# Decode attention: second group's key pages in a buffer of their own, its values in the first group's key buffer

## The chip, the cores and the metric

The kernel runs on one core of a Trainium2 chip. The metric is the device time of one execution in microseconds (us); several executions are taken and their median is compared. The core has five engines with queues of their own: TensorE (PE; PEld is its weight load), VectorE (DVE), ScalarE (ACT), GpSimd (POOL) and SyncE (SP). Transfers between the device's memory and the on-chip memory are started by instructions on SP, ACT or POOL and run on 16 DMA engines.

## The reference, cut to what matters

One layer of a hybrid decoder is computed for a prompt of 1024 tokens and for 8 sequences of 4 new tokens each, which have 1024 tokens in a paged cache. What the change touches is the selected-block and window attention of the 8 sequences:

```python
past_rows = cache_sel[layer, phys[..., None], in_page, :, g_ix]      # pages by page_table
rows = jnp.where((idx < n_past_blk)[..., None, None, None], past_rows, new_rows)
o_s = _sel_attend(qg, rows, idx, t, slopes)       # softmax over the selected blocks
kw = jnp.concatenate([cache_win, kv_win], axis=1) # 512 window rows and the new ones
o_w = _win_attend(qg, kw, kpos, t, slopes)
o = _combine(gg, o_c, o_s, o_w)                   # gated sum of compressed, selected, window
```

There are 8 query heads in 2 key/value groups, heads of 64; a page has 128 tokens, each sequence 8 pages. Of the 16 past blocks all but one are selected, so the kernel computes scores against all 8 pages and drops the weakest block by a large negative number. All numbers are float32.

## The kernel before, in words

The stages run one after the other, each in a block of its own, with all engines meeting at its end: input and modulation, projections, compression of keys and values, prompt attention (`stage_prompt_attention`), decode attention (`stage_sample_attention`), then the gated delta rule and the output. Within a block each engine runs its own list of instructions in the order written; semaphores (`wait_ge`, `then_inc`) order them between engines. A DMA adds 16 to its semaphore when it has landed.

Decode attention treats the 8 sequences as two groups of four (`for G in range(NG)`). For a group TensorE computes, in this order: the gate row (L484), scores against compressed keys and the new tokens (L486 to L488), then in one go scores against the 8 key pages of each sequence and its 512 window keys (L496: 12 products of 128x32 by 128x512 for a group, four sequences side by side in the array). Then VectorE, ScalarE and TensorE pass the softmaxes and their transposes to and fro: transpose of the compressed probabilities (L500), compressed values and importance (L503 to L506), masks, maxima and exponentials (L603 to L610 on VectorE, L549 and L551 on ScalarE), transposes of the probabilities (L511 to L520), copied out by ScalarE (L558). Last come the value products with the 8 value pages (L529), the new tokens (L531, L536) and the window values (L534), which VectorE weighs and adds (L626, L628) and multiplies into the output.

What the products read lies in four buffers: `kS` and `vS` with the 32 key and 32 value pages of a group (64 KB a page), `kW` and `vW` with its window keys and values (1 MB each). There is one of each, so both groups use the same ones in turn.

The loads are ordered by hand. `load_pages` (its DMA is L196) is a loop that runs on an engine: it reads a page number into a register and issues one DMA for that page. During prompt attention SP runs it for the first group's 32 key pages (`kS`, semaphore `ld_k`) and 32 value pages (`vS`, `ld_v`), then issues the 14 stores of the new cache rows (L733 to L741) and waits for them at the end. In decode attention SP loads two tables (L446, L447) and the first window keys (L452), POOL zeroes and fills the query tile `qs` from `qT` (L460, L464; semaphore `qs_ready`) and loads the first window values (L470). For the second group SP waits until the first group's scores are done (`sel_s`), loads key pages 0 to 15 into `kS`, then the window keys, waits until the first group's value products are done (`o_done`), and loads value pages 0 to 15 into `vS`. POOL does the same beside it: key pages 16 to 31, wait, window values, value pages 16 to 31. TensorE waits for all of a group's key pages and window keys ahead of L496 and for all its value pages and window values ahead of L529.

`T["qT"]` holds the queries, 4 x 1056 numbers per partition. Prompt attention reads it; in decode attention only the copies at L464 do.

Of the kernel before, what the change touches and what calls it, by code (L numbers as in the profile page):

```python
# [7 lines left out]
F32 = mybir.dt.float32  # L8
# [5 lines left out]
P = 128  # L14
# [10 lines left out]
PAGE = 128  # L25
NPAGE = 1024 // PAGE
# [3 lines left out]
WIN = 512  # L30
NG, SG = 2, 4
# [372 lines left out]
def stage_sample_attention(nc, T):  # L404

    HALF = SG * NPAGE // 2
    NK = PAGE * NPAGE
    VG = 18
    with ExitStack() as ctx:
# [2 lines left out]
        qs = sb("qs", [P, NB, 2, NJ, NT])  # L412
        tab = sb("tab", [P, 1840])
        sel = sb("sel", [NS, 2, P])
        kS, vS, ld_k, ld_v = T["kS"], T["vS"], T["ld_k"], T["ld_v"]
        kW = sb("kW", [P, SG, WIN])
        vW = sb("vW", [P, SG, 4, P])
        sc = sb("sc", [P, 63 + 1056 + 544])
        pT = sb("pT", [P, 15, P])
        sm = sb("sm", [P, 64])  # L420
# [8 lines left out]
        oP = ctx.enter_context(nc.psum_tensor("oP", [P, 512], F32))  # L429
        miscP = ctx.enter_context(nc.psum_tensor("miscP", [P, 512], F32))  # L430
        qs_zero, qs_ready, ld_t = sem("qs_zero"), sem("qs_ready"), sem("ld_tab")
        ld_kw, ld_vw, ld_k2, ld_v2 = sem("ld_kw"), sem("ld_vw"), sem("ld_k2"), sem("ld_v2")
        gate_sig, gate_row, cmp_s, sel_s = sem("gate_sig"), sem("gate_row"), sem("cmp_s"), sem("sel_s")
        v, e, pt_ready, pt_out, o_done, imp_p = sem("v"), sem("e"), sem("pt_ready"), sem("pt_out"), sem("o_done"), sem("imp_p")
        dve_step = sem("dve_step2")
# [7 lines left out]
        with nc.Block() as block:  # L443
            @block.sync
            def _(sp):
                sp.dma_start(sel[:], T["in"]["token_sel"]).then_inc(ld_t, 16)  # L446
                sp.dma_start(tab[:], T["in"]["sample_tab"]).then_inc(ld_t, 16)  # L447
                for G in range(NG):
                    if G:
                        sp.wait_ge(sel_s, 1)  # L450
                        load_pages(sp, T, G, 0, HALF, kS, T["in"]["sel_k"], ld_k)
                    sp.dma_start(kW[:], T["in"]["win_k"][G].rearrange("p (b t) -> p b t", b=SG)).then_inc(ld_kw, 16)  # L452
                    if G:
                        sp.wait_ge(o_done, 1)
                        load_pages(sp, T, G, 0, HALF, vS, T["in"]["sel_v"], ld_v)
                sp.wait_ge(ld_t, 32)

            @block.gpsimd
            def _(po):
                po.memset(qs[:], 0.0).then_inc(qs_zero, 1)  # L460
                po.wait_ge(qs_zero, 1)
                for g in range(2):
                    r = slice(g * HD, (g + 1) * HD)
                    po.tensor_copy(qs[r, :, g].rearrange("p b j t -> p j b t"), qTs[r, :, SEQ:TOK].rearrange("p j (b t) -> p j b t", b=NB)).then_inc(qs_ready, 1)  # L464
                for G in range(NG):
                    if G:
                        po.wait_ge(sel_s, 1)
                        load_pages(po, T, G, HALF, HALF, kS, T["in"]["sel_k"], ld_k2)
                        po.wait_ge(o_done, 1)
                    po.dma_start(vW[:], T["in"]["win_v"][G].rearrange("p (b n c) -> p b n c", b=SG, n=4)).then_inc(ld_vw, 16)  # L470
                    if G:
                        load_pages(po, T, G, HALF, HALF, vS, T["in"]["sel_v"], ld_v2)

            @block.tensor
            def _(pe):
                npt = 0
                pe.wait_ge(qs_ready, 2)
                pe.wait_ge(ld_t, 32)
                for G in range(NG):
                    lhs = lambda b: qs[:, G * SG + b].rearrange("p g j t -> p (g j t)")  # L480
                    lhs_all = qs[:, G * SG:(G + 1) * SG].rearrange("p b g j t -> p (b g j t)")

                    pe.wait_ge(gate_sig, 1)
                    pe.matmul(miscP[:, 0:24], sel[:, G, :], gts[:, :]).then_inc(gate_row, 1)  # L484
                    for b in range(SG):
                        pe.matmul(scoreP[32 * b:32 * b + 32, 0, 0:NCMP], lhs(b), kcT[:, G * SG + b, 0:NCMP])  # L486
                    pe.matmul(scoreP[:, 0, 64:96], lhs_all, kvT[:, 0, SEQ:TOK])
                    pe.matmul(scoreP[:, 0, 96:128], lhs_all, kvT[:, 1, SEQ:TOK]).then_inc(cmp_s, 1)  # L488
                    pe.wait_ge(ld_k, 16 * (SG * NPAGE + G * HALF))
                    if G:  # L490
                        pe.wait_ge(ld_k2, 16 * HALF)
                    pe.wait_ge(ld_kw, (G + 1) * 16)
                    for n in range(3):
                        for b in range(SG):
                            keys = kW[:, b, :] if n == 2 else kS[:, b, 4 * n:4 * n + 4, :].rearrange("p n t -> p (n t)")
                            mm = pe.matmul(scoreP[32 * b:32 * b + 32, 1 + n, :], lhs(b), keys)  # L496
                    mm.then_inc(sel_s, 1)

                    pe.wait_ge(v, VG * G + 3)
                    pe.transpose(ptP[0:NCMP, 0, 0:P], sc[:, C:C + NCMP], ident[:]).then_inc(pt_ready, 1)  # L500
                    pe.wait_ge(pt_out, 5 * G + 1)
                    for b in range(SG):
                        pe.matmul(oP[32 * b:32 * b + 32, 0:P], pT[0:NCMP, 0, 32 * b:32 * b + 32], vc[:, G * SG + b, :])  # L503
                    pe.matmul(miscP[:, 32:48], pT[0:NCMP, 0, :], tab[0:NCMP, c_map:c_map + 16]).then_inc(imp_p, 1)
                    pe.wait_ge(v, VG * G + 4)
                    pe.matmul(miscP[:, 64:80], tab[:, c_agg:c_agg + P], imp_r[:]).then_inc(imp_p, 1)  # L506

                    pe.wait_ge(e, 3 * G + 2)
                    for grp in range(2):
                        for n in range(4):  # L510
                            mm = pe.transpose(ptP[:, 1 - grp, n * P:(n + 1) * P], sc[:, S0 + (4 * grp + n) * P:S0 + (4 * grp + n + 1) * P], ident[:])  # L511
                        mm.then_inc(pt_ready, 1)
                    pe.wait_ge(pt_out, 5 * G + 2)
                    pe.wait_ge(e, 3 * G + 3)
                    for n in range(4):
                        mm = pe.transpose(ptP[:, 1, n * P:(n + 1) * P], sc[:, W0 + n * P:W0 + (n + 1) * P], ident[:])
                    mm.then_inc(pt_ready, 1)
                    pe.wait_ge(pt_out, 5 * G + 3)
                    pe.transpose(ptP[0:NS, 0, 0:P], sc[:, S1:S1 + NS], ident[:])
                    pe.transpose(ptP[0:NS, 0, P:2 * P], sc[:, W1:W1 + NS], ident[:]).then_inc(pt_ready, 1)  # L520
                    pe.wait_ge(pt_out, 5 * G + 5)
                    pe.wait_ge(ld_v, 16 * (SG * NPAGE + G * HALF))
                    if G:
                        pe.wait_ge(ld_v2, 16 * HALF)
                    pe.wait_ge(ld_vw, (G + 1) * 16)
                    quads = [slice(32 * b, 32 * b + 32) for b in range(SG)]
                    for n in range(8):
                        for b, c in enumerate(quads):
                            pe.matmul(oP[c, P:2 * P], pT[:, 1 + n, c], vS[:, b, n, :], start=(n == 0), stop=False, skip_group_check=True)  # L529
                    for c in quads:  # L530
                        pe.matmul(oP[c, P:2 * P], pT[0:NS, 9, c], kvt[0:NS, QT, 3 * P:4 * P], start=False, stop=True, skip_group_check=True)  # L531
                    for n in range(4):
                        for b, c in enumerate(quads):
                            pe.matmul(oP[c, 2 * P:3 * P], pT[:, 10 + n, c], vW[:, b, n, :], start=(n == 0), stop=False, skip_group_check=True)  # L534
                    for c in quads:
                        mm = pe.matmul(oP[c, 2 * P:3 * P], pT[0:NS, 14, c], kvt[0:NS, QT, 5 * P:6 * P], start=False, stop=True, skip_group_check=True)  # L536
                    mm.then_inc(o_done, 1)
                    pe.wait_ge(v, VG * G + 17)
                    pe.transpose(miscP[:, P:2 * P], oz[:].rearrange("p g d -> p (g d)"), ident[:]).then_inc(o_done, 1)
                    pe.wait_ge(v, VG * G + 18)  # L540
# [101 lines left out]
def stage_prompt_attention(nc, T):  # L642
# [40 lines left out]
    with ExitStack() as ctx:  # L683
# [40 lines left out]
        with nc.Block() as block:  # L724
            @block.sync
            def _(sp):

                load_pages(sp, T, 0, 0, SG * NPAGE, T["kS"], T["in"]["sel_k"], T["ld_k"])
                load_pages(sp, T, 0, 0, SG * NPAGE, T["vS"], T["in"]["sel_v"], T["ld_v"])

                o, sel = T["out"], lambda c: slice(c * 2 * P, (c + 1) * 2 * P)
                rows = lambda ap: ap.rearrange("a b t k g d -> (a b t) (k g d)")
# [1335 lines left out]
def build(nc, ins, outs):  # L2068
    T = {"in": ins, "out": outs}
    with ExitStack() as ctx:  # L2070
# [10 lines left out]
        with ExitStack() as nsa:  # L2081
# [25 lines left out]
            with ExitStack() as part:  # L2107

                T["kS"] = part.enter_context(nc.sbuf_tensor("kS", [P, SG, NPAGE, PAGE], F32))
                T["vS"] = part.enter_context(nc.sbuf_tensor("vS", [P, SG, NPAGE, P], F32))  # L2110
                T["ld_k"], T["ld_v"] = (part.enter_context(nc.semaphore(n)) for n in ("ld_k", "ld_v"))
                stage_prompt_attention(nc, T)
                stage_sample_attention(nc, T)
        stage_gdn_and_output(nc, T)
# [143 lines left out]
```

## Time and profile before

| | us |
|---|---|
| median of 3 runs | 1756.95 |
| lowest and highest run | 1751.79, 1769.64 |
| the profiled execution | 1757.56 |
| its span from first to last instruction | 1755.9 |
| prompt attention within the span | about 324.7 to 571.5 |
| decode attention within the span | 571.8 to 648.9 |

The profile is of one execution. Times in its rows count from the start of the span; "busy" is the time in which an engine's instructions ran, PEclk the share of full speed that TensorE's clock was granted (0.5 is 1.2 GHz, 1.0 is 2.4 GHz). In timelines and lists of waits, what stands in brackets is the idle time of the engine just ahead of the instruction and what ended it.

### The profile page before, as it was taken

The numbers are of one execution on the slowest core, as the hardware profiler recorded it, in microseconds if no ns is written. First come the engines' busy times: TensorE is split into PE (matmuls) and PEld (weight loads), VectorE is DVE, ScalarE is ACT, GpSimd is POOL, SyncE is SP. The second block draws the span as 40 slices with busy tenths as digits, with TensorE's granted clock in tenths as the row PEclk, the third lists the DMA queues.
The fourth block names the chain that finished last, engine by engine and source line by source line (L and its number), as shares of the span: only waits on it lengthen the run. The fifth ranks groups of instructions, "written<-read, shape, count | busy, mean of one in ns | idle before, by whom it ended". The sixth has DMA issues, their size and how long they took to land. (4 is left out here: it accounts for less than half of the span.)

```text
span 1755.9 us, 29917 instructions
## 1 busy us (share of the span) xinstructions
PE 1561.9 (89%) x12182; PEld 1038.7 (59%) x12182; DVE 579.8 (33%) x1400; ACT 412.5 (23%) x984; POOL 221.3 (13%) x330
## 2 busy tenths in 40 slices
PE   4899998999999449999978788876799999999998
PEld 3555667667767226666656666665466666665442
DVE  4211100377766223347404444443531001100233
ACT  2100011376665112122313333332200000000110
POOL 0000000255544210000020111112200000000000
PEclk8999999699999669999979989996699999999999
DMA  9302203213100340100310000000313001100121
GB/s 395 128 0 88 83 23 94 58 46 125 61 2 2 129 138 24 48 25 24 28 37 2 2 2 2 2 2 4 105 51 120 35 35 39 46 23 0 48 72 54
DMA packets 58266, 96.83 MB, mean 55 GB/s; under 512 B 17914, under 2 KB 46106, under 8 KB 53978
## 3 DMA queue, kind: packets, MB, share of 16 engines
q1 hardware_dynamic: 53322, 84.37, 14.5%
q10 hardware_dynamic: 3504, 6.42, 1.1%
q0 software_dynamic: 1312, 4.20, 0.7%
q8 instruction: 97, 1.59, 0.4%
q14 instruction: 31, 0.25, 0.0%
HBM read 86.58 MB, written 12.55 MB: 56 GB/s over the span
## 5 line engine op out<-in xcount | busy, mean ns | idle before, releaser
L180 PE MATMUL ogP<-hT,ow 128*128 128x352 f32 x768 | 232.6, 463 | 10.3 <-DMA oo<-in_w_o 10.3
L180 PE MATMUL gfP<-hT,gw 128*128 128x352 f32 x768 | 234.6, 463 | 5.7 <-DMA gw<-in_w_feat 5.7
L180 PEld LDWEIGHTS ogP<-hT,ow 128*128 128x128 f32 x768 | 147.2, 192 | 94.2 <-DMA oo<-in_w_o 11.9
L180 PEld LDWEIGHTS gfP<-hT,gw 128*128 128x128 f32 x768 | 145.1, 192 | 82.6 <-DMA gw<-in_w_feat 5.9
L902 POOL TENSOR_SCALAR ss<-ss,inv,gates 128x640 f32<-128x640 f32 (+7 forms) x128 | 99.4, 782 | 442.3 <-DVE inv L862 442.3
L180 PE MATMUL featP<-hT,w 128*128 128x352 f32 x384 | 115.5, 460 | 0.0
L242 PE MATMUL tokP<-cmp_place,hT 128*128 128x404 f32 (+1 forms) x288 | 98.0, 503 | 1.2 <-PEq L2103 1.2
L180 PEld LDWEIGHTS featP<-hT,w 128*128 128x128 f32 x384 | 72.2, 190 | 39.2 <-issue 0.7
L815 ACT ACTIVATE ss<-ss,low 128x640 f32<-128x640 f32 (+7 forms) x128 | 92.6, 725 | 7.6 <-DVE low L850 5.6
L1955 ACT ACTIVATE sg<-ogP 128x1056 f32<-128x1056 f32 x16 | 16.8, 1051 | 327.4 <-PE ogP L180 327.4
L772 PE MATMUL tP<-ident,ss 128*128 128x128 f32 (+6 forms) x592 | 84.5, 286 | 2.1 <-DVE ppT L718 2.1
L758 PE MATMUL sP<-zbT,qT 64*128 64x512 f32 (+3 forms) x384 | 77.5, 510 | 4.2 <-DVE low L846 2.3
L242 PEld LDWEIGHTS tokP<-cmp_place,hT 128*128 128x128 f32 (+1 forms) x288 | 52.0, 181 | 47.0 <-issue 9.1
L772 PEld LDWEIGHTS tP<-ident,ss 128*128 128x128 f32 (+6 forms) x592 | 63.6, 140 | 21.3 <-issue 12.9
L784 PE MATMUL poP<-ppT,kvt 128*64 128x128 f32 x1056 | 75.4, 284 | 0.0
L2041 PE MATMUL ogP<-qkv,mT 128*128 128x512 f32 (+1 forms) x160 | 71.0, 602 | 3.2 <-PEq L1873 3.2
L1346 PE MATMUL psT<-ident,x 128*128 128x128 f32 x192 | 40.3, 292 | 34.6 <-ACT xt L1575 34.3
L784 PEld LDWEIGHTS poP<-ppT,kvt 128*64 128x64 f32 x1056 | 57.0, 138 | 14.3 <-issue 13.2
L846 DVE CUSTOM_DVE_ANT_0 ss<-sP,dist 128x128 f32<-128x128 f32 (+7 forms) x96 | 61.5, 666 | 7.9 <-PE sP L758 4.1
L829 ACT ACTIVATE ppT<-tP 128x512 f32<-128x512 f32 (+5 forms) x84 | 44.9, 539 | 77.9 <-PE tP L772 77.6
L1714 DVE TENSOR_TENSOR yy<-psA,lvl 128x256 f32<-128x256 f32 x96 | 37.2, 420 | 72.6 <-PE psA L1361 72.6
L1939 PE MATMUL ooP<-zbT,oo 128*128 128x352 f32 x192 | 58.2, 460 | 0.4 <-DVE zbT L1963 0.4
(381 smaller groups left out, 2033.9 us busy)
## 6 DMA issues: line engine op xcount, KB each, us to landing
xc<-in_w_ada SPq DMA_DIRECT2D x4, 2048.0 KB, 21.4
gw<-in_w_feat SPq DMA_DIRECT2D x7, 1024.0 KB, 4.9
ow<-in_w_gm SPq DMA_DIRECT2D x7, 1024.0 KB, 5.0
xc<-in_cmp_pool SPq DMA_DIRECT2D x48, 128.0 KB, 2.1
hT<-in_xT SPq DMA_DIRECT2D x8, 528.0 KB, 7.3
w<-in_w_feat SPq DMA_DIRECT2D x4, 1024.0 KB, 5.0
qkv<-in_w_out SPq DMA_DIRECT2D x2, 2048.0 KB, 11.8
qkv<-in_x SPq DMA_DIRECT2D x8, 512.0 KB, 3.5
```

Of the source, the lines that this page charges most:

```text
L180: mm = pe.matmul(out[:, b, 0:TB], w[:, k, ft * P:(ft + 1) * P], x[:, k, b * TB:(b + 1) * TB], start=(k == 0), stop=(k == KT - 1))
L242: mm = pe.matmul(tokP[0:m, n % 2, 0:KVH], hT[:, k, t * P:t * P + m], wt[h][:, k, :], start=(k == 0), stop=(k == KT - 1))
L758: last[g] = pe.matmul(sP[g][:, c // 512, 0:m], q(g), kvT[half[g], kind, k0 + c:k0 + c + m])
L772: mm = pe.transpose(tP[0:keys, k % BATCH, (2 * m + g) * P:(2 * m + g + 1) * P], ss[:, u % RING, g, c:c + keys], ident[:])
L784: mm = pe.matmul(oP[half[g], 0:P], v, pT[k % PT_RING][0:keys, 2 * m + g, :], start=(k == base[2 * p] and m == 0), stop=(br == 2), skip_gro ...
L815: e = act.activation(x, x, ACT.Exp, bias=low[:, u % 4, g, 0:1], scale=-1.0, accum_out=sums[:, u % 4, g, 0:1])
L829: copy_out(act, u, k, pt_act, lambda dst, src: act.activation(dst, src, ACT.Copy))
L846: x = dve.tensor_tensor_reduce(out=ss[:, u % RING, g, 0:n], in0=flat[:, 0:n], in1=table, scale=-head_slope(g, j), scalar=GUARD, op0=ALU.ad ...
L902: po.tensor_scalar(x, x, inv[:, u % 4, g, 0:1], gate(1 + kind), ALU.mult, ALU.mult).then_inc(scaled, 1)
L1346: mm = pe.transpose(Tb[:, 0, (2 * a + q) * P:(2 * a + q + 1) * P], x[:, a, q].rearrange("p e n -> p (e n)"), ident[:])
L1939: mm = pe.matmul(oP[:, b, 0:TB], wo[f % 2][:, c, k, :], src[:, k, b * TB:(b + 1) * TB], start=(k == 0), stop=(k == NJ - 1))
L2041: mm = pe.matmul(bank(t)[0:m, c, :], mT[:, k, t * P:t * P + m], wf[:, k, c * 512:(c + 1) * 512], start=(k == 0), stop=(k == KT - 1))
```

## The change

A third page buffer, `kN`, takes the place of `kW` and `vW`, which become two slices of the query tile `qT`. `kN` gets the second group's 32 key pages, loaded by SP during prompt attention behind the first group's pages and ahead of the stores. The second group's value pages go to `kS`, the first group's key buffer, as soon as `sel_s` says that the first scores are done. Since `kW` and `vW` lie in `qT`, their first loads wait for `qs_ready`. For the second group SP now issues the window keys first and then value pages 0 to 15; POOL issues value pages 16 to 31, waits for `o_done`, and issues the window values.

```diff
-        kS, vS, ld_k, ld_v = T["kS"], T["vS"], T["ld_k"], T["ld_v"]
-        kW = sb("kW", [P, SG, WIN])
-        vW = sb("vW", [P, SG, 4, P])
+        ld_k, ld_v, ld_kn = T["ld_k"], T["ld_v"], T["ld_kn"]
+        kSG, vSG = (T["kS"], T["kN"]), (T["vS"], T["kS"])
+        place = T["qT"][:].rearrange("p j t -> p (j t)")
+        kW = place[:, 0:SG * WIN].rearrange("p (b t) -> p b t", b=SG)
+        vW = place[:, SG * WIN:2 * SG * WIN].rearrange("p (b n c) -> p b n c", b=SG, n=4)
...
                 for G in range(NG):
                     if G:
                         sp.wait_ge(sel_s, 1)
-                        load_pages(sp, T, G, 0, HALF, kS, T["in"]["sel_k"], ld_k)
-                    sp.dma_start(kW[:], T["in"]["win_k"][G].rearrange("p (b t) -> p b t", b=SG)).then_inc(ld_kw, 16)
+                    else:
+                        sp.wait_ge(qs_ready, 2)
+                    sp.dma_start(kW, T["in"]["win_k"][G].rearrange("p (b t) -> p b t", b=SG)).then_inc(ld_kw, 16)
                     if G:
-                        sp.wait_ge(o_done, 1)
-                        load_pages(sp, T, G, 0, HALF, vS, T["in"]["sel_v"], ld_v)
+                        load_pages(sp, T, G, 0, HALF, vSG[G], T["in"]["sel_v"], ld_v)
...
                 for G in range(NG):
                     if G:
                         po.wait_ge(sel_s, 1)
-                        load_pages(po, T, G, HALF, HALF, kS, T["in"]["sel_k"], ld_k2)
+                        load_pages(po, T, G, HALF, HALF, vSG[G], T["in"]["sel_v"], ld_v2)
                         po.wait_ge(o_done, 1)
-                    po.dma_start(vW[:], T["in"]["win_v"][G].rearrange("p (b n c) -> p b n c", b=SG, n=4)).then_inc(ld_vw, 16)
-                    if G:
-                        load_pages(po, T, G, HALF, HALF, vS, T["in"]["sel_v"], ld_v2)
+                    else:
+                        po.wait_ge(qs_ready, 2)
+                    po.dma_start(vW, T["in"]["win_v"][G].rearrange("p (b n c) -> p b n c", b=SG, n=4)).then_inc(ld_vw, 16)
...
-                    pe.wait_ge(ld_k, 16 * (SG * NPAGE + G * HALF))
-                    if G:
-                        pe.wait_ge(ld_k2, 16 * HALF)
+                    pe.wait_ge(ld_kn if G else ld_k, 16 * SG * NPAGE)
                     pe.wait_ge(ld_kw, (G + 1) * 16)
...
                 load_pages(sp, T, 0, 0, SG * NPAGE, T["kS"], T["in"]["sel_k"], T["ld_k"])
                 load_pages(sp, T, 0, 0, SG * NPAGE, T["vS"], T["in"]["sel_v"], T["ld_v"])
+                load_pages(sp, T, 1, 0, SG * NPAGE, T["kN"], T["in"]["sel_k"], T["ld_kn"])
...
+                T["kN"] = part.enter_context(nc.sbuf_tensor("kN", [P, SG, NPAGE, PAGE], F32))
```

At L496 and L529 TensorE reads `kSG[G]` and `vSG[G]` instead of `kS` and `vS`.

## Rows read from the trace of the kernel before

**Rows 1.** The page: TensorE's busy time, and its granted clock in 40 slices.
```profile
PE 1561.9 (89%) x12182; PEld 1038.7 (59%) x12182; DVE 579.8 (33%) x1400; ACT 412.5 (23%) x984; POOL 221.3 (13%) x330
...
PEclk8999999699999669999979989996699999999999
```

**Rows 2.** TensorE's waits in decode attention: waited for, us in total, times, longest.
```profile
PE scoreP L496 <- DMA kS<-in_sel_k: 10.3, 1, 10.3
...
PE oP L529 <- DMA vS<-in_sel_v: 5.1, 1, 5.1
```

**Rows 3.** Timeline of SyncE in decode attention: start us, length us, what.
```profile
588.53 22.73 SPq L196 DMA_DIRECT2D kS<-in_sel_k  x16
611.47 0.35 SPq L452 DMA_DIRECT2D kW<-in_win_k  x1
612.80 22.67 SPq L196 DMA_DIRECT2D vS<-in_sel_v  x16
```

**Rows 4.** Timeline of TensorE and VectorE in both groups of decode attention.
```profile
582.10 3.64 PE L496 MATMUL scoreP<-kS,qs 128*32 128x512 f32 x16 [2.79 <-DMA kW<-in_win_k]
...
587.23 0.32 PE L500 MATMUL ptP<-ident,sc 128*63 128x128 f32 x1
...
599.40 2.54 PE L529 MATMUL oP<-vS,pT 128*32 128x128 f32 x64 [0.52 <-ACT pT L558]
...
618.08 3.42 PE L496 MATMUL scoreP<-kS,qs 128*32 128x512 f32 x16 [10.28 <-DMA kS<-in_sel_k]
...
622.29 0.32 PE L500 MATMUL ptP<-ident,sc 128*63 128x128 f32 x1
...
639.08 3.64 PE L529 MATMUL oP<-vS,pT 128*32 128x128 f32 x64 [5.13 <-DMA vS<-in_sel_v]
...
645.66 0.48 DVE L626 TENSOR_SCALAR oz<-oP,sm 128x64 f32<-128x64 f32 x2 [13.24 <-PE oP L536]
```

**Rows 5.** Stretches of decode attention: busy us by engine, granted clock, DMA share, GB/s.
```profile
582.10:587.23 5.13, 5.13 (x25) 1.10 (x25) 0.00 (x0) 0.00 (x0) 0.00 (x0) 0.52 0.00 0
599.40:603.80 4.40, 4.26 (x112) 3.28 (x112) 0.00 (x0) 0.00 (x0) 1.60 (x3) 0.86 0.33 93
606.50:618.05 11.55, 1.29 (x14) 1.03 (x14) 1.44 (x7) 0.44 (x2) 4.27 (x8) 0.54 0.64 203
...
618.08:622.29 4.21, 4.21 (x24) 1.01 (x25) 0.00 (x0) 0.00 (x0) 1.60 (x3) 0.64 0.75 250
639.08:645.66 6.58, 6.44 (x112) 4.92 (x112) 0.00 (x1) 0.00 (x0) 0.00 (x0) 0.55 0.01 2
```

**Rows 6.** GpSimd's timeline; its key issues (ns); landings of value pages, then window values.
```profile
572.20 0.63 POOL L464 COPY qs<-qT 64x128 f32<-64x128 f32 x2
...
612.62 0.54 POOL L470 DMA_DIRECT2D vW<-in_win_v  x1
...
L196 POOL DMA_DIRECT2D kS<-in_sel_k x16: 534/534/550, 589.1 to 612.0; - x16
...
DMA to landing us min/median/max: 1.7/2.0/6.8
...
DMA to landing us min/median/max: 8.8/9.2/9.6
```

**Rows 7.** SyncE in prompt attention: its timeline, then its wait at the stage's end.
```profile
373.16 46.56 SPq L196 DMA_DIRECT2D vS<-in_sel_v  x32
...
SPq L724 <- PEq L724: 118.4, 1, 118.4
```

**Rows 8.** Stretches of prompt attention and of the recurrent stage, columns as in rows 5.
```profile
420.00:440.00 20.00, 20.00 (x210) 15.17 (x208) 14.14 (x50) 14.23 (x40) 10.91 (x16) 1.00 0.69 245
460.00:480.00 20.00, 20.00 (x212) 14.97 (x210) 14.22 (x50) 13.92 (x39) 9.63 (x13) 1.00 0.01 2
1020.00:1040.00 20.00, 16.33 (x331) 13.24 (x330) 9.92 (x21) 7.87 (x23) 1.04 (x1) 1.00 0.01 2
1040.00:1060.00 20.00, 16.93 (x247) 13.36 (x239) 5.75 (x15) 5.83 (x15) 4.08 (x4) 0.74 0.01 2
```

More of the change, by code:

```diff
@@ L431, in stage_sample_attention @@
         qs_zero, qs_ready, ld_t = sem("qs_zero"), sem("qs_ready"), sem("ld_tab")
-        ld_kw, ld_vw, ld_k2, ld_v2 = sem("ld_kw"), sem("ld_vw"), sem("ld_k2"), sem("ld_v2")
+        ld_kw, ld_vw, ld_v2 = sem("ld_kw"), sem("ld_vw"), sem("ld_v2")
         gate_sig, gate_row, cmp_s, sel_s = sem("gate_sig"), sem("gate_row"), sem("cmp_s"), sem("sel_s")
@@ L494, in _ @@
                         for b in range(SG):
-                            keys = kW[:, b, :] if n == 2 else kS[:, b, 4 * n:4 * n + 4, :].rearrange("p n t -> p (n t)")
+                            keys = kW[:, b, :] if n == 2 else kSG[G][:, b, 4 * n:4 * n + 4, :].rearrange("p n t -> p (n t)")
                             mm = pe.matmul(scoreP[32 * b:32 * b + 32, 1 + n, :], lhs(b), keys)
@@ L528, in _ @@
                         for b, c in enumerate(quads):
-                            pe.matmul(oP[c, P:2 * P], pT[:, 1 + n, c], vS[:, b, n, :], start=(n == 0), stop=False, skip_group_check=True)
+                            pe.matmul(oP[c, P:2 * P], pT[:, 1 + n, c], vSG[G][:, b, n, :], start=(n == 0), stop=False, skip_group_check=True)
                     for c in quads:
@@ L2110, in build @@
                 T["vS"] = part.enter_context(nc.sbuf_tensor("vS", [P, SG, NPAGE, P], F32))
-                T["ld_k"], T["ld_v"] = (part.enter_context(nc.semaphore(n)) for n in ("ld_k", "ld_v"))
+                T["kN"] = part.enter_context(nc.sbuf_tensor("kN", [P, SG, NPAGE, PAGE], F32))
+                T["ld_k"], T["ld_v"], T["ld_kn"] = (part.enter_context(nc.semaphore(n)) for n in ("ld_k", "ld_v", "ld_kn"))
                 stage_prompt_attention(nc, T)
```

## Prediction

> **What bounds the kernel now.** I read the page's busy shares and its row of granted clock first [rows 1]. TensorE is busy for 89% of the span, so time is to be had only where it stands idle or runs slowly, and the clock row shows the slices with a 6; two neighbouring ones, near 570 to 660 us, are the decode attention that the change touches. I then read the list of waits of TensorE in that stage [rows 2]. Apart from the waits inside the softmax chain and one for the first table, the longest is one of 10.3 us for key pages before the second group's scores; a little below stands one of 5.1 us for value pages. The reader is to see that both belong to the second group alone.
>
> The SyncE timeline says why [rows 3]. The first group's scores release SyncE at 588.5 us; it then issues 16 key pages in 22.7 us, 1.42 us a page, with the window keys only behind them at 611.47. Two such page loops run side by side, the other on GpSimd [rows 6], and yet the DMA engines are busy for 0.33 to 0.64 of the time [rows 5]: issue sets the pace, not bytes. The value pages repeat it from 612.8 to 635.5.
>
> The Trainium skill (DMA: Bandwidth & Descriptors, section "Issuing engines are not separate DMA queues") says that starting transfers from several engines saves only the sequencer's time to start them, usually small beside the transfer. By that rule the 32 pages (2 MB) and the window keys would have been there long before 607.8, no wait would exist and the change would be worth nothing; the measured 10.28 us wait decides against it here, and I give it no chance of its own.
>
> Last, TensorE's own timeline of both groups [rows 4] gives every step's length twice, with and without a wait.
>
> **Part 1: keys of the second group are loaded during prompt attention.** SyncE issues 32 more pages (a register load and a DMA each) after its 64 others. The 32 value pages before them took 46.56 us from 373.16 [rows 7], so the new loop runs from about 419.8 to 466.4, and the output stores behind it (14 DMAs) start 46.5 us later. When these had landed, SyncE still waited 118.4 us for TensorE's end of the stage [rows 7]. So 118.4 - 46.5 = 71.9 us of cover remain. No engine waits for a store, and the keys are needed 140 us after the loop's end. Cost to the stage's engines: with the DMA engines 0.69 busy, 210 matmuls ran in 20 us, with 0.01 busy 212 [rows 8]; I take 0, with about 1% of a 46.5 us loop (0.4 us) as the bound.
>
> In the decode stage 16 key loads leave SyncE and 16 leave GpSimd. TensorE's wait of 10.28 us ahead of the second group's scores goes: they can start at 618.08 - 10.28 = 607.80 [rows 4], if the window keys are there. What is late next? Those window keys now go out at once when the first scores are done, near 588.5; before they had landed by 618.08, at most 6.6 us after their issue at 611.47 [rows 3, 4]. So they are there by about 595. **-10.28 us.**
>
> **Part 2: values of the second group go into the first group's key buffer.** That buffer is free after the first scores, so both value loops start near 588.5 instead of 612.8. On SyncE one window-key issue stands ahead of them; from 611.47 to the next page is 1.33 us [rows 3]. 588.5 + 1.3 + 22.7 = 612.5 for its last page, plus 6.8 us at the worst landing seen for such a page [rows 6]: 619.3. GpSimd's 16 pages take the place of its 16 key pages, so its window values go out at 612.62 as before [rows 6] and, with the longest landing of 9.6 us [rows 6], are there by 622.2. The wait that is queued behind these pages, for the first group's output, is met by 603.8, where VectorE takes that output up [rows 5].
>
> When does TensorE want them? From the first transpose of a group to the value matmuls the first group needs 599.40 - 587.23 = 12.17 us, the second 639.08 - 622.29 = 16.79 [rows 4]: the difference, 4.62 us, is the wait for values (the list's 5.1 us counts from TensorE's last transposes, half a microsecond earlier). After the change: scores at 608.0, their step 4.7 us (below), 12.17 us of chain: 624.9. Values are there at 622.2, with 2.7 us in hand. **-4.62 us.**
>
> The Trainium skill (SBUF — State Buffer, section "Who interferes with whom") says that a VectorE copy in a two-port mode keeps GpSimd from writing its DMA descriptors. By that rule GpSimd's pages would slip beside VectorE's work; its 16 key issues here took 534 to 550 ns with VectorE at work between [rows 6], so I give it no term, and it raises the chance of the first rival a little.
>
> **Part 3: the window buffers lie in the query tile, so their first loads wait.** SyncE's and GpSimd's loads now wait for the two copies out of that tile, over at 572.20 + 0.63 = 572.83 [rows 6], and the loads went out about a quarter of a microsecond ahead of that before. Behind SyncE's wait stands only the window-key load. The first scores wait for it (2.79 us of the idle time ahead of 582.10 [rows 4]), so a later issue comes through at 0 to 0.3 us; I take **+0.2**. Later waits of the two queues are met by then.
>
> **Part 4: the clock.** Over the second group's scores the clock was 0.64 and they took 4.21 us, over the first's 0.52 and 5.13 us [rows 4, 5]. The new scores start where the clock was low (0.54 on average from 606.5 to 618.05 [rows 5]), straight after matmuls. I take 4.7 us, between the rows: **+0.5** (0 to +0.9). The value step (L529 to VectorE's L626) took 4.40 us at 0.86 in the first group, straight behind transposes, and 6.58 at 0.55 in the second, after the wait [rows 5]. Without the wait the second resembles the first: **-2.2** (-2.8 to 0).
>
> **Sum.** -10.28 - 4.62 + 0.2 + 0.5 - 2.2 = -16.4 us, with ends of -17.7 (no cost of parts 3 and 4, the value step 2.8 shorter) and -13.7 (+0.3, +0.9, the value step unchanged). All that follows is relative to the end of this stage. The profiled execution took 1757.56 us, its span 1755.9 with 1.7 around it; 1757.56 - 16.4 = 1741.2. It lies 0.6 us above the median of the three runs (1756.95), which I leave alone.
>
> **Rivals.**
> 1. A new wait takes the old one's place: the window values, last in GpSimd's queue, come late. It decides if they land more than 12.3 us after 612.62. For it: they are 1 MB behind 16 pages. Against: 8.8 to 9.6 us with more traffic beside them [rows 6]. Were all 4.62 us back and the value step slow again (2.2): 1741.2 + 6.8 = 1748.0.
> 2. The clock stays at its lower level through the second value step although the wait is gone: 1741.2 + 2.2 = 1743.4. For it: 0.55 in this very step before. Against: the first group's 0.86 in the same place without a wait [rows 5].
> 3. The clock does better: the scores, coming straight behind matmuls, run at full speed, half of 5.13 us instead of 4.7: 1741.2 - 2.1 = 1739.1. Against: a mean of 0.54 just there [rows 5].
> 4. Slower than before: everything after shifts by 16 us, and the clock falls at other places in the later recurrent stage. A 20 us stretch there at 0.74 had 247 matmuls where its neighbour at 1.00 had 331 [rows 8]: about 5 us lost. It decides from four such stretches more than before (4 x 5 = 20 us, more than 16.4): about 1761. For it: three runs of this one program lie between 1751.79 and 1769.64. Against: nothing in the change reaches that stage, and a shift can as well save stretches.
>
> That the change doesn't do what it says I see only as rival 1; the keys have 140 us of slack.
>
> **How the numbers follow.** Forecast 0.54, rival 1 0.08, rival 2 0.22, rival 3 0.12, rival 4 0.04. The bound of 1%, about what a measurement of this kernel tells from no change, is 17.6 us: 1739.4. The forecast stands 1.8 us short of it, while runs of one kernel lie 5 us below to 13 us above their median; so I give it 0.42 to be measured beyond the bound, rival 2 0.2, rival 3 0.6, the others nearly none: 0.23 + 0.04 + 0.07 = 0.34, and 0.35 with what rival 1 adds. Slower by over 1%: half of rival 4 and a little for the spread, 0.03. The rest, 0.62, is within 1%. The range runs from rival 3 less the 5 us of spread (1734) to rival 1 plus 2 (1750).
>
> **What would show it.** Right: the second group's scores start within 0.5 us of the end of its compressed scores, with no DMA wait ahead; the value matmuls follow the last copy by ScalarE, near 625; the stage ends near 632.5 instead of 648.9; SyncE's wait at the end of prompt attention shrinks from 118 to about 72 us, and prompt attention ends at the same time as before. Wrong: a DMA wait ahead of L529 (rival 1); a value step of over 6 us (rival 2); a score step near 2.6 us (rival 3); the stage 16 us shorter but the later stages longer (rival 4). A prompt attention that ends more than 1 us later would contradict part 1, first group's scores later than 582.5 part 3.

## The result and the profile after

| | before | changed |
|---|---|---|
| median of 20 runs each, us | 1769.77 | 1744.62 |
| lowest and highest, us | 1751.79, 1778.49 | 1740.01, 1766.47 |
| the profiled execution, us | 1757.56 | 1754.49 |
| its decode attention, first load to the next stage's first, us | 77.06 | 59.95 |

The ratio is 0.9894 with a 95% interval of 0.9868 to 0.9919: 1.06% faster, between 0.81 and 1.32%, or 14 to 23 us. It leaves out slow runs, those more than 1.5% above the fastest of their kernel; over all 20 the medians lie 25 us apart and the means 19. The forecast was -16.4 us (0.93%) and "within 1%" as the likeliest outcome. The measured gain lies just beyond that bound, and its interval reaches to both sides of it. In the trace the stage itself is 17.1 us shorter.

First the waits of TensorE in decode attention of the changed kernel, columns as in [rows 2]:

```profile
PE miscP L486 <- DMA tab<-in_sample_tab: 5.9, 1, 5.9
PE gfP L180 <- DMA gw<-in_w_feat: 5.6, 1, 5.6
...
PE scoreP L496 <- DMA qT<-in_win_k: 2.8, 1, 2.8
PE oP L529 <- ACT pT L558: 1.0, 2, 0.5
```

Both waits of [rows 2] are gone. What remains are the first loads of the stage, the first window keys (now in `qT`), and the next stage's first weights. The timelines answer to [rows 3] and [rows 4]; SyncE:

```profile
415.96 46.64 SPq L196 DMA_DIRECT2D kN<-in_sel_k  x32
462.82 0.41 SPq L734 DMA_DIRECT2D out_cmp_p<-kvt  x1
...
569.93 0.34 SPq L448 DMA_DIRECT2D sel<-in_token_sel  x1
...
586.87 22.70 SPq L196 DMA_DIRECT2D kS<-in_sel_v  x16
629.88 0.62 SPq L958 DMA_DIRECT2D gw<-in_w_feat  x1
```

TensorE and VectorE:

```profile
579.95 3.64 PE L496 MATMUL scoreP<-kS,qs 128*32 128x512 f32 x16 [2.75 <-DMA qT<-in_win_k]
...
605.72 0.39 PE L490 MATMUL scoreP<-zbT,qs 128*128 128x32 f32 x2
606.04 3.60 PE L496 MATMUL scoreP<-kN,qs 128*32 128x512 f32 x16
...
610.45 0.32 PE L500 MATMUL ptP<-ident,sc 128*63 128x128 f32 x1
...
622.62 2.21 PE L529 MATMUL oP<-kS,pT 128*32 128x128 f32 x64 [0.52 <-ACT pT L558]
...
626.68 0.48 DVE L626 TENSOR_SCALAR oz<-oP,sm 128x64 f32<-128x64 f32 x2 [6.10 <-PE oP L536]
```

The second group's scores follow the compressed scores without a bracket, that is, without idle time; the value products wait 0.52 us, for ScalarE's copy and not for a DMA. Step by step, from the start of the stage (571.80 before, 569.93 after):

| step | predicted, us | measured, us |
|---|---|---|
| start of the first scores: 10.30 to 10.02 | +0.2 | -0.28 |
| first scores to the end of the second group's compressed scores: 25.70 to 26.09 | 0 | +0.39 |
| wait for keys: 10.28 to 0 | -10.28 | -10.28 |
| second score step: 4.21 to 4.41 | +0.5 | +0.20 |
| L500 to L529: 16.79 to 12.17 | -4.62 | -4.62 |
| value step: 6.58 to 4.06 | -2.2 | -2.52 |
| sum | -16.4 | -17.11 |

And yet the two profiled executions differ by 3.1 us only. Most of the time came back in the recurrent stage. Here is that stage, from its first product to the output stage's first, in the kernel before and then in the changed one (columns as in [rows 5]):

```profile
901.77:1264.21 362.44, 277.26 (x4676) 217.80 (x4677) 151.06 (x320) 115.42 (x307) 65.24 (x56) 0.87 0.05 11
```

```profile
882.95:1259.50 376.55, 293.11 (x4677) 231.11 (x4677) 151.36 (x320) 115.30 (x307) 65.29 (x56) 0.82 0.05 10
```

The same instructions took 14.1 us longer at a mean granted clock of 0.82 instead of 0.87; VectorE, ScalarE and GpSimd were busy for the same time in both. Whether this belongs to the change or to the single execution is the question that the experiments had to settle, beside that of the two waits. "Time at half clock" below is worked out from a mean granted clock c over a time t: 2 x (1 - c) x t, as if the clock had only its two levels.

### The profile page after: what moved, and what is told of

Same layout as the page of the kernel before. It is cut to its first block and busy times, and to the rows that moved or that the text cites. A ratio compares the mean times of both kernels' runs of the same rounds, so it can differ in the third digit from the quotient of the medians.

```text
span 1752.9 us, 29916 instructions
## 1 busy us (share of the span) xinstructions
PE 1578.4 (90%) x12182; PEld 1050.4 (60%) x12182; DVE 580.1 (33%) x1400; ACT 412.5 (24%) x984; POOL 212.9 (12%) x314
```

## The experiments

Stage lengths are from each run's trace, first load of decode attention to first load of the next stage; ratios are to the kernel before on the same chip.

**Keys alone.** The values go into `vS` again, after the first group's output.

```diff
-        kSG, vSG = (T["kS"], T["kN"]), (T["vS"], T["kS"])
+        kSG, vSG = (T["kS"], T["kN"]), (T["vS"], T["vS"])
...
+                        sp.wait_ge(o_done, 1)
                         load_pages(sp, T, G, 0, HALF, vSG[G], T["in"]["sel_v"], ld_v)
...
-                        po.wait_ge(sel_s, 1)
-                        load_pages(po, T, G, HALF, HALF, vSG[G], T["in"]["sel_v"], ld_v2)
                         po.wait_ge(o_done, 1)
...
+                    if G:
+                        load_pages(po, T, G, HALF, HALF, vSG[G], T["in"]["sel_v"], ld_v2)
```

> Only the key half of the change: the second group's keys wait in the third buffer, but its values go into the value buffer again, after the first group's output is done. Theory A (two separate waits, each paid for by its own late load): the score wait stays gone, but the value loads start about 32.5 us after the stage's start instead of 17, their last page lands near 59.5 us, the value products want them near 52.7 us, so a new wait of 6 to 8 us stands before L529 and the value step falls back to over 6 us. The stage is then about 68 to 69 us long (before 77.1, after 60.0), the kernel 0.4 to 0.5% faster than before. Theory B (there was one cause, the late keys, and the value wait only followed from it): hardly any wait before L529, stage 60 to 62 us, as fast as the whole change.

Measured: ratio 0.9950 (0.9912 to 0.9987), stage 67.41 us.

```profile
629.86 3.64 PE L530 MATMUL oP<-vS,pT 128*32 128x128 f32 x64 [7.20 <-DMA vS<-in_sel_v]
```

A new wait of 7.2 us stands before the value products, and their 64 matmuls take 3.64 us as they did before, where the whole change has 2.21. Theory A holds, B falls: without the second buffer swap the later load only moves the wait. Two of its sizes were missed: the stage is 0.6 us shorter than the 68 expected, and the value step took 5.57 us at a granted clock of 0.66, not over 6.

**Values alone.** `kN` gets the second group's values during prompt attention; its keys go to `kS` once the first scores are done.

```diff
+        kSG, vSG = (T["kS"], T["kS"]), (T["vS"], T["kN"])
...
-                load_pages(sp, T, 1, 0, SG * NPAGE, T["kN"], T["in"]["sel_k"], T["ld_kn"])
+                load_pages(sp, T, 1, 0, SG * NPAGE, T["kN"], T["in"]["sel_v"], T["ld_kn"])
```

The loads of both queues and TensorE's waits follow.

> Only the value half, the other way round: the second group's values wait in the third buffer from prompt attention on, its keys are loaded into the first group's key buffer when the first scores are done, window keys ahead of them. Theory A: the value products wait for nothing, but a wait of 6 to 8 us for key pages stands before the second group's scores (wanted 36 us after the stage's start, landed at 42 to 44), a bit less than the 10.3 us of before because the window keys no longer come last; stage 67 to 69 us, kernel 0.45 to 0.6% faster than before. Theory B: the score wait is the whole matter, so the gain is only the 2 to 4 us by which the window keys come earlier, stage 73 to 75 us.

Measured: ratio 0.9952 (0.9909 to 0.9996), stage 65.98 us.

```profile
606.45 0.39 PE L490 MATMUL scoreP<-zbT,qs 128*128 128x32 f32 x2
613.09 3.64 PE L498 MATMUL scoreP<-kS,qs 128*32 128x512 f32 x16 [6.25 <-issue]
```

The score wait is 6.25 us. The profile puts it down to "issue", that is, to nothing it can see; but GpSimd sent off the last key page at 611.00, and with the median landing of these pages, 2.0 us, it was there at 613.0, when the scores start. It is the gap to look at, not its label. The stage is 1 us shorter than expected, and the value step kept its short form (2.30 us for the 64 matmuls). Theory A holds here too. Each half gains 9.7 to 11.1 us in the stage and leaves a wait of 6 to 7; only both together gain 17.1.

**Window keys in a buffer of their own.** The wait on the query copies goes with it.

```diff
-        kW = place[:, 0:SG * WIN].rearrange("p (b t) -> p b t", b=SG)
+        kW = sb("kW", [P, SG, WIN])[:]
...
-                    else:
-                        sp.wait_ge(qs_ready, 2)
```

> The whole change, but the window keys have a buffer of their own again and their first load does not wait for the query copies. Theory A (part 3 of the prediction costs 0 to 0.3 us): first scores start 10.0 to 10.3 us after the stage's start, as with the change, since the three loads together are bound by bytes; time the same as the change within 0.2%. Rival: the wait on the copies delays the first scores by as much as it delays the issue, so they start 0.3 us or more earlier here.

Measured: ratio 0.9916 (0.9872 to 0.9959), first scores 9.61 us after the stage's start. Six traces with the gated load lie between 9.67 (values alone) and 10.29 us (keys alone), with the change itself at 10.02; the kernel before, ungated, has 10.30. So 9.61 us misses the 10.0 to 10.3 of theory A and, 0.41 us below the change, meets the rival's sign; but it lies only 0.06 us below the lowest of the six. The load itself went out 0.2 us sooner than with the gate (0.85 us after the stage's start against 1.05). A cost of the gate, if any, is inside the scatter of 0.6 us; the rival is neither shown nor excluded below 0.4 us. The two ratios, 0.9916 and 0.9894, have intervals that overlap.

**A later end.** Ten memsets on VectorE at the end of the changed stage.

```diff
+                for _ in range(10):
+                    link(dve.memset(sc[:], 0.0))
```

> The whole change, with ten memsets of a scratch tile added one behind the other on VectorE at the end of decode attention, some 10 to 20 us in which TensorE stands idle, so that the later stages start about as late as they did before the change. Theory A (the gain is the 17 us by which the stage is shorter; what comes after runs the same whenever it starts): the time is that of the change plus the length of the memsets by the trace, within 4 us. Rival C (part of the measured gain is that the recurrent stage, starting at another moment, keeps its clock better): the time returns to the level of the kernel before or above it although the memsets are shorter than the gain, with the granted clock of the whole span as low as in runs of the kernel before.

Measured: ratio 1.0013 (0.9980 to 1.0045), median 1768.0 us.

```profile
624.47 1.44 DVE L641 MEMSET sc<- 128x1663 f32 x1 [0.41 <-DVE zaT L637]
626.33 1.44 DVE L641 MEMSET sc<- 128x1663 f32 x1 [0.41 <-DVE sc L641]
```

One memset per 1.86 us, ten 18.6 us; the stage is 77.09 us long, by chance what it was before the change (77.06; its other steps were 1.5 us shorter in this trace than in the change's first), and so is the time, within 0.45%. The runs of the change (27 with those below) have a mean span of 1745.9 us, and 1745.9 + 18.6 = 1764.5 stands against the mean of 1765.9 here: within the 4 us of theory A. By medians it is 1745.0 + 18.6 = 1763.6 against 1768.0, 4.4 us and just outside. Since the memsets came out longer than the gain, the time alone could not tell C apart; the clock says more. Take each run's time at half clock from its mean clock and span. Less the part that falls into decode attention in the trace, its mean is 201 us before the change (46 runs, standard error 4), 193 after it (20, standard error 5), 197 here (12, standard error 3). The 7 to 8 us between the first two are worth about 2.6 us at the price found below, with a standard error of 2.2: an effect of this kind is not shown, and one of more than about 7 us is excluded.

**The change once more.** The same kernel, for new runs.

> The changed kernel once more, unaltered, to learn how large its gain is against new runs of before. Theory A (the gain is the 17.1 us by which decode attention is shorter in the trace, all else is the spread that the granted clock gives to any run): ratio about 0.990, between 0.987 and 0.993, and over all runs of both kernels the means differ by 15 to 19 us. Theory C (the change gains some microseconds more in later stages): ratio below 0.987, and runs with equal granted clock differ by clearly more than the stage explains.

Measured: ratio 0.9875 (0.9817 to 0.9933), median 1745.9 us, the interval wide because few runs were taken. All runs with a span on record together: 1763.8 us before (46), 1745.9 changed (27), a difference of 17.9 us with a standard error of 2.0. Theory A's 17.1 lies well inside that, and theory C is left with 0.8 us, give or take 2.0. The second trace has the stage from here to here:

```profile
571.62 0.35 SPq L448 DMA_DIRECT2D sel<-in_token_sel  x1
...
630.54 0.63 SPq L958 DMA_DIRECT2D gw<-in_w_feat  x1
```

These are 58.92 us, 18.1 less than before. So the stage's gain is known to about 1 us from single traces. The recurrent stage took 383.8 us in this trace, 21 more than in that of before.

Last, two edits that go at what the waits of the changed kernel still show.

**Window values later.** GpSimd's first window values wait for the window keys to land.

```diff
-                        po.wait_ge(qs_ready, 2)
+                        po.wait_ge(ld_kw, 16)
```

> The change, but GpSimd issues the first group's window values only when its window keys have landed. Theory A (at the stage's start the loads of table, window keys and window values share the DMA engines, and the scores wait for their bytes): table and window keys alone are 1.9 MB, so the first scores start 7 to 8 us after the stage's start instead of 10.0, and the stage is 2 to 3 us shorter, 57 to 58 us; the window values land near 13 us, wanted near 27. Rival: the window keys' own latency sets the 10 us, then nothing changes.

Measured: ratio 0.9849 (0.9780 to 0.9917), first scores 7.83 us after the stage's start (10.02 with the change), stage 58.07 us, 1.9 shorter where 2 to 3 were expected. As theory A had it, the scores' wait for the window keys depended on the window values loaded beside them. That the two shared the DMA engines' time is the likeliest reading: ahead of the first scores these moved 3.1 MB with the change (307 GB/s for 10.02 us, 0.79 busy) and 2.0 MB here (258 GB/s for 7.83 us, 0.70 busy), less by the 1 MB of the window values.

```profile
580.83 3.52 PE L496 MATMUL scoreP<-kS,qs 128*32 128x512 f32 x16 [0.56 <-DMA qT<-in_win_k]
```

**Next stage's first weights early.** They go into the tile of the prompt's keys, which is free after the second group's compressed values; TensorE's first two products read them there.

```diff
+                sp.wait_ge(imp_p, 3)
+                sp.dma_start(T["gw_first"], T["in"]["w_feat"][4].rearrange("p (k n) -> p k n", k=KT)).then_inc(T["ld_gw"], 16)
                 sp.wait_ge(ld_t, 32)
```

> The change, and the first weights of the next stage are loaded during the second group of decode attention, into a tile whose keys have been read for the last time. Theory A (the 5.6 us wait of TensorE at the start of the next stage is for these weights alone): the first product of that stage starts within 1 us of the stage's start instead of 4.3 us after it, the kernel gains 3 to 4.5 us more, ratio to before about 0.988. Rival: another first-use cost or the clock takes the place of the wait and less than 1.5 us remain.

Measured: ratio 0.9883 (0.9820 to 0.9946). From the stage's start to the next stage's first product 59.03 us, against 64.27 in the first trace of the change and 63.13 in the second.

```profile
626.66 5.76 PE L180 MATMUL gfP<-hT,zbT 128*128 128x352 f32 x13 [1.37 <-PEq L445]
```

The product starts as the stage does, as theory A had it; what is left ahead of it is the meeting of the engines at the stage's end. The gain of 4.1 to 5.2 us, by the trace it is held against, is in the traces; the ratio does not resolve it.

**Both.**

> The change with both of the last two edits. If they add up: 5 to 7.5 us less than the change by the trace from the start of decode attention to the first product of the next stage (64.3 us there with the change, 57 to 59 here), ratio to before about 0.986 to 0.987. If TensorE's clock or the loads' sharing ties them together, less than the sum.

Measured: ratio 0.9878 (0.9811 to 0.9946), median 1740.7 us of 6 runs, against 1745.9 of 7 for the change beside it. From the stage's start to the next stage's first product 55.73 us: 8.5 less than in the first trace of the change and 7.4 less than in the second, and shorter than the 57 to 59 expected. Against the first trace the two alone gained 5.2 us and 1.8 us (62.52 for the later window values), 7.0 together; the short value step appears here too (1.95 us for its 64 matmuls, where the later window values alone had 2.84). By its trace this is the shortest of the versions run; by the runs it beats the kernel before, and its lead over the change isn't resolved.

**The price of the clock.** In ten traces, two of the change and one of every other kernel, the recurrent stage took between 362.4 and 386.3 us, and its time at half clock, summed over stretches of 10 us, was between 96 and 164 us. With 0.35 us for each of those us taken off, all ten lie between 328.4 and 329.6 us. The longest is that of the early weights:

```profile
874.19:1260.45 386.26, 305.50 (x4676) 239.81 (x4677) 151.48 (x320) 115.37 (x307) 65.72 (x56) 0.79 0.05 10
```

Over all runs with a clock on record the span, too, falls on one line for each kernel with the slope of 0.35 us (one slope fitted to all kernels), and a scatter of 1.6 us about it, where the runs of before alone scatter by some 9. The runs of before have 256 us at half clock on average, and 0.35 x 256 = 90 us, an estimate, is 5% of the span. The Trainium skill (TensorE: Matmul & The Clock Gate, section "What's actually happening") puts the penalty of the ramp at less than 1% of a typical kernel's span; that is the ramp alone, and the 5% here hold every stretch at half clock. So 13.3 of the 14.1 us that the profiled execution of the change lost in the recurrent stage are a matter of that execution's clock (134 us at half clock against 96). The other nine traces lost 2 to 24 us there against the trace of before, which had caught a run with little half clock: 230 us over its span, where the mean of its runs is 256.

## Why the prediction was right or wrong

*What bounds the stage.* Right. Issue sets the pace: 16 pages still take 22.70 us on SyncE, and two halves of the change each left a wait of 6 to 7 us. The prediction's "0.33 to 0.64" of DMA share passes over the 0.75 that [rows 5] show at 618.08, while the value pages were loaded; these took 22.67 us all the same.

*Part 1.* Right to the digit for the wait. The new loop ran 415.96 to 462.6, the stores behind it; SyncE's wait at the end of prompt attention shrank from 118.4 us to 74.4 (about 72 predicted):

```profile
SPq L724 <- PEq L724: 74.4, 1, 74.4
```

Prompt attention took 247.05 us before and 249.76 after, 2.7 longer, which by the prediction's own sign (more than 1 us) would speak against this part. It is the clock: with its price taken off (23.9 and 30.8 us at half clock) 238.7 and 239.0 are left, and between 238.3 and 239.3 in all nine traces with the new loop. Two of these nine, early weights and both, have the 23.9 us of before and took 246.7 us each. So the 0 to 0.4 us given for it hold.

*Part 2.* Right. The value products wait for no DMA; the window values went out at 610.66 behind the last page and, with the longest landing in their view (8.8 us), were there by 619.5, 3 us before they were wanted (2.7 predicted). The rule of the Trainium skill (SBUF — State Buffer, section "Who interferes with whom") that spoke against it left no mark: GpSimd's 16 page issues took 534 to 550 ns again.

*Parts 3 and 4, the terms that were mis-sized.* I booked +0.2 for the window gate, +0.5 for the score step and -2.2 for the value step; measured were -0.28 (inside the scatter between traces), +0.20 and -2.52, and +0.39 in the first group that I had not booked. Together 0.7 us: -17.1 instead of -16.4, well inside the ends of -17.7 and -13.7. That the wait makes the value step slow is shown by the keys alone: behind a wait of 7.2 us it took 5.57 us at 0.66, and 4.06 at 0.93 without one.

*How the numbers follow: the step that failed.* The mechanism and the sum held; what failed is the step from the sum to "within 1%", to which I gave 0.62. It took 1% (17.6 us) for "about what a measurement of this kernel tells from no change". With 20 runs of each kernel the interval is 0.26% to either side, and a gain of 16 us stands clear of no change. My three runs of before, 18 us apart, could not show that. The forecast also stood nearer to the bound than I wrote: 17.6 - 16.4 is 1.2 us, and the 1.8 of the prediction came of counting the forecast from the profiled execution and the bound from the median. The sum with its measured terms, 17.1 us, is still 0.5 us inside the bound, the second trace's 18.1 us is beyond it, and the measured 1.06% has the bound inside its interval. So the mis-sized terms did not carry the gain over the bound by themselves, and on which side it came out was near to chance; 0.62 against 0.35 was too sure.

The time itself, 1741.2 us forecast and 1744.62 measured, is near in part by luck. I took three runs of before as its level; over 20 runs their median is 13 us higher (1769.77 against 1756.95), because the clock spreads them, and the medians lie 25 us apart, more than the sum.

*The rivals.* 1 (late window values) did not happen. 2 (half clock through the value step) did not: 4.06 us. 3 (scores at full speed) did not: 4.41 us. 4 (the recurrent stage gives it back) is what both profiles of the changed kernel look like, 17.1 us gained and 14.1 lost, 18.1 gained and 21 lost; the runs show that it is spread and not an effect of the change, for outside decode attention they have no more time at half clock than the runs of before (193 us against 201).

## What to carry to other kernels

When one wait is fed by a load, ask which load is next in that queue: here half of the change gained 10 us and left a wait of 7, and only freeing the second buffer as well removed both. A single profile before and one after can hide a real gain of 17 us behind the clock of another stage; compare the changed stage with itself, take the price of low clock from stages that did not change, and only then look at the total. And where a forecast lies close to a bound, give the two sides of the bound nearly equal chances, and ask what spread the runs have before taking the bound for "no change".

## What the hardware showed that was not expected

The recurrent stage, the same instructions in every kernel, varied by 24 us (362.4 to 386.3) between executions, and time at half clock explained all but 1.2 us of it, at 0.35 us per us. That the price is below the half which a bound by matmuls alone would give (1.2 against 2.4 GHz) fits what the stage's rows show: TensorE is busy for 277 of 362 us and waits for others in the rest. What makes the clock fall more in one execution than in another stays open; no run here was made for it.
